# First layer's shift and scale summed feature by feature, among the first products

**Profile.** One profiled execution on the slowest core, in us unless ns is written; L12 is line 12 of the kernel. 1 busy time (PEld: TensorE's weight loads), 2 busy tenths in 40 slices (PEclk: granted clock), 3 DMA queues, 4 the chain that ended last, 5 costly groups with the idle time before them and its releaser, 6 DMA issues. The chain is left out here.

```text
span 1819.5 us, 26567 instructions
## 1 busy us (share of the span) xinstructions
PE 1720.2 (95%) x10286; PEld 1468.6 (81%) x10286; DVE 1346.0 (74%) x2523; ACT 847.7 (47%) x1476; POOL 55.0 (3%) x113
## 2 busy tenths in 40 slices
PE   4899999888999999999999998999998999999997
PEld 3788877676787888877788776988898888999997
DVE  6677874765999999967974577688975445765594
ACT  2623334735544552245553455433344467665541
POOL 0910000000000000000000000000000000000000
PEclk9999999999999999999999999999999999999998
DMA  8343432032222235743553101555455454444442
GB/s 313 119 146 111 137 117 70 1 111 74 93 93 93 94 100 197 245 152 116 165 172 117 46 1 56 200 164 155 156 185 188 134 168 139 140 128 128 151 158 86
DMA packets 65462, 237.45 MB, mean 131 GB/s; under 512 B 7423, under 2 KB 8888, under 8 KB 65080
## 3 DMA queue, kind: packets, MB, share of 16 engines
q1 hardware_dynamic: 63416, 233.13, 39.3%
q10 hardware_dynamic: 1920, 2.63, 0.5%
HBM read 234.41 MB, written 1.05 MB: 129 GB/s over the span
## 5 line engine op out<-in xcount | busy, mean ns | idle before, releaser
L460 PE MATMUL banks<-m,weights_high 128*128 128x256 f32 (+1 forms) x4336 | 1043.7, 334 | 32.0 <-DVE weights_low L496 25.4
L460 PEld LDWEIGHTS banks<-m,weights_high 128*128 128x128 f32 x4336 | 735.8, 191 | 123.4 <-issue 23.7
L460 PE MATMUL banks<-m,weights_low 128*128 128x256 f32 (+1 forms) x2168 | 713.6, 329 | 0.0
L496 DVE TENSOR_TENSOR weights_low<-weight_ring,weights_high 128x1024 fp32r<-128x1024 f32 x293 | 355.5, 1222 | 229.0 <-ACT weights_high L491 228.2
L460 PEld LDWEIGHTS banks<-m,weights_low 128*128 128x128 f32 x2168 | 414.4, 191 | 38.6
L491 ACT ACTIVATE weights_high<-weight_ring 128x1024 fp32r<-128x1024 f32 x293 | 309.1, 1057 | 245.3 <-PE banks L460 167.0
L628 DVE SCALAR_TENSOR_TENSOR m<-m,columns 128x189 f32<-128x189 f32 (+4 forms) x856 | 321.8, 452 | 24.6 <-ACT m L568 24.4
L767 DVE SCALAR_TENSOR_TENSOR m<-weight_ring,m 128x1024 bf16<-128x1024 f32 x184 | 225.1, 1224 | 18.7 <-DMA weight_ring<-in_weights 12.9
L567 ACT ACTIVATE m<-banks,columns 128x512 f32<-128x512 f32 (+1 forms) x120 | 83.2, 694 | 305.8 <-PE banks L460 305.8
L460 PE MATMUL banks<-m,weight_ring 128*128 128x256 f32 x704 | 152.1, 379 | 0.0
L460 PEld LDWEIGHTS banks<-m,weight_ring 128*128 128x128 f32 x704 | 133.7, 190 | 18.1
(11 more groups left out here) (383 smaller groups left out, 1637.2 us busy)
## 6 DMA issues: line engine op xcount, KB each, us to landing
weight_ring<-in_weights SPq DMA_DIRECT2D x433, 512.0 KB, 3.6
x<-in_tokens SPq DMA_DIRECT2D x1, 2048.0 KB, 14.7
m<-in_cmp_w SPq DMA_DIRECT2D x1, 2048.0 KB, 7.4
m<-in_cond SPq DMA_DIRECT2D x2, 512.0 KB, 5.5
out<-x ACTq DMA_DIRECT2D x8, 128.0 KB, 2.0
columns<-in_columns SPq DMA_DIRECT2D x1, 633.0 KB
m<-in_rg_w ACTq DMA_DIRECT2D x1, 512.0 KB, 3.4
m<-in_spatial_w ACTq DMA_DIRECT2D x1, 512.0 KB
```

What stands on the lines that cost most here:

```text
L460: mm = pe.matmul(out, lhsT, rhs, start=p.start and i == 0, stop=p.stop and i == len(passes) - 1)
L496: dve.tensor_tensor(w_lo[:, g % PARTS, :], K.ring[:, PLACE[PRODUCT_BLOCKS[g]] % RING, :], w_hi[:, g % PARTS, :].bitcast(F32), ALU.subtract ...
```

**Old kernel.**

| | before |
|---|---|
| time, median of 3 runs | 1820.94 us (1817.55 to 1822.69) |
| the profiled execution | 1821.2 us, span 1819.5 us |
| TensorE busy | 1720.2 us (95%) |
| VectorE busy | 1346.0 us (74%) |
| ScalarE busy | 847.7 us (47%) |
| VectorE, one modulation instruction (L767), mean | 1224 ns |
| DMA rate over the span | 131 GB/s |

**Task.**

```
mod_l = silu(c) @ mod_w[layer] + mod_b[layer]        # latent tokens
mod_c = silu(c_ctx) @ mod_w[layer] + mod_b[layer]    # context tokens
shift, scale, gate, ... = split(mod, 6, axis=-1)
h = rms_norm(x, norm_mix_g) * (1 + scale) + shift
z = h @ even_w_in
```

**Modification.**

`setup` now does only the shift and the scale of features 0 to 2: three shift blocks on TensorE, three scale blocks on VectorE. The ten blocks of features 3 to 7 move into the first stage of products (`NormaliseFirst`): their five shift blocks, and the scale blocks of features 4 and 6, are summed on TensorE between the products of the features, and the scale blocks of features 3, 5 and 7 on VectorE. ScalarE makes the high part of a feature directly after its scale and shift. The tokens are loaded after the second weight block instead of after the fifth, the columns after the fifth. The squares are written to four buffers in turn (before, two), and `fill` goes from 24 to 12.

```diff
--- before.py
+++ after.py
@@ -97,8 +97,10 @@
 MOD_FIRST = 16
-MOD_PE = 4
-SQUARES_AT = 2
+SHIFT_BLOCKS, SCALE_BLOCKS = range(0, KD), range(KD, 2 * KD)
+EARLY = 3
+SCALE_PE = (4, 6)
+MOD_PE = list(SHIFT_BLOCKS) + [KD + k for k in SCALE_PE]
 MOD_EVEN = 44
 MOD_DOWN = 27
 MOD_ODD = 42
@@ -106,7 +108,8 @@
 DOWN_TOGETHER = 2
 MOD_SSD = 25
-STREAM = spread_among(blocks_of("mod0")[:MOD_PE], blocks_of("mod0")[MOD_PE:MOD_FIRST]) + blocks_of("even_in")[:TOGETHER] \
+STREAM = [k + side for k in range(EARLY) for side in (0, KD)] + blocks_of("even_in")[:TOGETHER] \
+    + [k + side for k in range(EARLY, KD) for side in (0, KD)] \
     + spread_among(blocks_of("mod0")[MOD_FIRST:MOD_EVEN], blocks_of("even_in")[TOGETHER:]) \
     + blocks_of("even_out")[:TOGETHER] + spread_among(blocks_of("mod0")[MOD_EVEN:], blocks_of("even_out")[TOGETHER:]) \
     + blocks_of("up0") + blocks_of("down0")[:DOWN_FIRST] \
@@ -194,7 +197,7 @@
         self.release = {}
         self.parts_ready = []
         self.parts_used = []
-        self.n_product_blocks, self.last_place = 0, MOD_FIRST
+        self.n_product_blocks, self.last_place = 0, 2 * EARLY
         self.pool = [count(f"stage_signal{i}") for i in range(80)]
         self.free = list(self.pool)
         self.issued = 0
@@ -433,6 +436,7 @@
                     for j, it in enumerate(r):
                         p = it.products[k]
                         if prepare and j == 0 and e * len(it.products) + k < prepare.n:
+                            prepare.tensor(pe, k)
                             pe.wait_ge(*prepare.ready.at(e * len(it.products) + k + 1))
                         if it.of_posts and not posts_seen:
                             pe.wait_ge(*posted.at(k + 1))
@@ -726,11 +730,13 @@
         self.K, self.cond = K, cond
         self.unread = K.take(D, dtype=BF16)
         self.turned = K.take(KD, 2)
-        self.planned = K.mod_done.total
+        self.planned, self.n_summed, self.sum_index = K.mod_done.total, 0, {}
     def plan_tensor(self, blocks):
-        for i, b in enumerate(blocks):
-            self.K.release[PLACE[b]] = (self.K.mod_summed.sem, i + 1)
+        for b in blocks:
+            self.n_summed += 1
+            self.sum_index[b] = self.n_summed
+            self.K.release[PLACE[b]] = (self.K.mod_summed.sem, self.n_summed)
     def plan(self, blocks):
         for b in blocks:
@@ -747,12 +753,12 @@
         act.activation(self.turned, self.turned, ACT.Silu).then_inc(*self.K.silued.up())
         act.activation(self.cond, self.cond, ACT.Silu).then_inc(*self.K.silued.up())
-    def sum(self, pe, b):
-        K, j = self.K, b - FIRST_TILE["mod0"] // TPB
+    def sum(self, pe, b, out):
+        K = self.K
         pe.wait_ge(*K.silued.at(1))
         wait_loaded(K, pe, PLACE[b])
         for k in range(KD):
-            mm = pe.matmul(K.bank[:, 0, 2 * j:2 * j + 2], K.ring[:, PLACE[b] % RING, k * P:k * P + P],
+            mm = pe.matmul(out, K.ring[:, PLACE[b] % RING, k * P:k * P + P],
                            self.turned[:, k, :], start=k == 0, stop=k == KD - 1)
         mm.then_inc(*K.mod_summed.up())
@@ -767,13 +773,10 @@
             dve.scalar_tensor_tensor(self.unread, K.ring[:, place % RING, :], 1.0, self.cond[:, c, :],
                                      ALU.mult, ALU.mult, accum_out=K.mod[:, layer, j, c:c + 1]).then_inc(*K.mod_done.up())
-    def take_sums(self, dve, n):
-
-        K = self.K
-        dve.wait_ge(*K.mod_summed.now())
-        m = K.mod[:, 0, 0:n, :]
-        dve.tensor_tensor(m, K.bank[:, 0, 0:2 * n].rearrange("p (j c) -> p j c", c=2), last(K.col("mod_b0", 0, n), 2),
-                          ALU.add)
+    def take_sums(self, dve, j, n, sums):
+
+        m = self.K.mod[:, 0, j:j + n, :]
+        return dve.tensor_tensor(m, sums.rearrange("p (j c) -> p j c", c=2), last(self.K.col("mod_b0", j, n), 2), ALU.add)
     def end(self, dve, blocks):
@@ -864,6 +867,9 @@
             self.place = [self.plain[:, k, :] for k in range(KD)]
         else:
             self.parts = [K.h_parts(self.width, k) for k in range(KD)]
+
+    def tensor(self, pe, k):
+        pass
     def scalar_first(self, act):
         K = self.K
@@ -941,6 +947,79 @@
             dve.tensor_tensor(lo, self.place[k], hi.bitcast(F32), ALU.subtract).then_inc(*self.ready.up())
+class NormaliseFirst(Normalise):
+
+
+    def __init__(self, K, modulator, gain, rows, rstd):
+        Normalise.__init__(self, K, 0, gain, (0, 0, KD), rows, rstd)
+        self.modulator = modulator
+
+    def take(self, rows):
+        Normalise.take(self, rows)
+        self.on_tensor = [[k] + ([KD + k] if k in SCALE_PE else []) for k in range(KD)]
+        self.modulator.plan_tensor([b for k in range(EARLY, KD) for b in self.on_tensor[k]])
+        self.modulator.plan([KD + k for k in range(EARLY, KD) if k not in SCALE_PE])
+        (self.vector_step,) = self.K.counts(1)
+
+    def sums(self, k, b):
+        at = 2 if b >= KD else 0
+        return self.K.bank[:, 4 + k % 4, at:at + 2]
+
+    def tensor(self, pe, k):
+        if EARLY <= k + 1 < KD:
+            for b in self.on_tensor[k + 1]:
+                self.modulator.sum(pe, b, self.sums(k + 1, b))
+
+    def scalar(self, act):
+        K = self.K
+        for k in range(KD):
+            act.wait_ge(*self.scaled.at(max(k + 1, EARLY)))
+            act.wait_ge(*self.normed.at(k + 1))
+            for a, b, which in REGIONS:
+                part = self.place[k][:, a:b]
+                ins = act.activation(part, part, ACT.Identity, bias=K.mod[:, 0, k, which:which + 1],
+                                     scale=self.amp[:, which, k:k + 1])
+            ins.then_inc(*self.whole.up())
+            act.wait_ge(*self.whole.at(k + 1))
+            act.activation(self.parts[k][0], self.place[k], ACT.Copy).then_inc(*self.high.up())
+
+    def gains(self, dve, a, b):
+        K = self.K
+        for which in range(2):
+            ins = dve.scalar_tensor_tensor(self.amp[:, which, a:b], K.mod[:, 0, KD + a:KD + b, which], 1.0,
+                                           K.col(self.gain, a, b - a), ALU.add, ALU.mult)
+        return ins
+
+    def vector_first(self, dve):
+        self.gains(dve, 0, EARLY).then_inc(*self.scaled.up(EARLY))
+        for k in range(EARLY):
+            self.norm(dve, k)
+
+    def modulate(self, dve, k):
+        K, link = self.K, Link(dve, self.vector_step)
+        if k in SCALE_PE:
+            dve.wait_ge(K.mod_summed.sem, self.modulator.sum_index[KD + k])
+            link(self.modulator.take_sums(dve, KD + k, 1, self.sums(k, KD + k)))
+        else:
+            self.modulator.block(dve, PLACE[KD + k], KD + k)
+            dve.wait_ge(*K.mod_done.now())
+            m = K.mod[:, 0, KD + k, :]
+            link(dve.tensor_scalar(m, m, K.col("mod_b0", KD + k), None, ALU.add))
+            dve.wait_ge(K.mod_summed.sem, self.modulator.sum_index[k])
+        self.modulator.take_sums(dve, k, 1, self.sums(k, k))
+        self.gains(dve, k, k + 1).then_inc(*self.scaled.up())
+
+    def vector(self, dve):
+        for k in range(KD):
+            if k + EARLY < KD:
+                self.norm(dve, k + EARLY)
+            hi, lo = self.parts[k]
+            dve.wait_ge(*self.high.at(k + 1))
+            dve.tensor_tensor(lo, self.place[k], hi.bitcast(F32), ALU.subtract).then_inc(*self.ready.up())
+            if EARLY <= k + 2 < KD:
+                self.modulate(dve, k + 2)
+
+
 class SumSquares(Beside):
@@ -952,10 +1031,11 @@
         self.K, self.t0, self.beside = K, t0, beside
         self.squared, self.added, self.summed = K.counts(3)
         if not first:
-            self.place([K.take(T - t0) for _ in range(3 if beside else 2)])
+            self.place([K.take(T - t0) for _ in range(3 if beside else 5)])
     def place(self, rows):
-        self.sq, self.acc = rows[0:2], rows[-1]
+        self.sq, self.acc = rows[:-1], rows[-1]
+        self.n_sq = len(self.sq)
     def borrow(self, rows, finished):
         self.place(rows[0:3])
@@ -965,11 +1045,11 @@
         act.wait_ge(*made)
         if self.beside and k >= 3:
             act.wait_ge(*self.added.at(k - 2))
-        if not self.beside and k >= 2:
-            act.wait_ge(*self.summed.at(k - 1))
+        if not self.beside and k >= self.n_sq:
+            act.wait_ge(*self.summed.at(k - self.n_sq + 1))
         if k == 0:
             act.preload_act_table_set(LOG_EXP)
-        out = self.acc if self.beside and k == 0 else self.sq[k % 2]
+        out = self.acc if self.beside and k == 0 else self.sq[k % self.n_sq]
         act.activation(out, self.K.x[:, k, self.t0:T], ACT.Square).then_inc(*self.squared.up())
     def total(self, pe, squares, start, stop):
@@ -977,7 +1057,7 @@
     def add(self, pe, k):
         pe.wait_ge(*self.squared.at(k + 1))
-        self.total(pe, self.sq[k % 2], k == 0, k == KD - 1).then_inc(*self.summed.up())
+        self.total(pe, self.sq[k % self.n_sq], k == 0, k == KD - 1).then_inc(*self.summed.up())
     def scalar(self, act, item, emptied):
```

(37 more changed lines are left out.)

**Estimate beforehand.** VectorE's twelve blocks were taken to bound the opening stage before the change. The opening gains 15 us and the first stage of products, a serial chain, loses 20: 5 us slower, 1826 us, range 1817 to 1836 us.

**Effect.** The kernel now needs 1.1% more time.

| | before | after |
|---|---|---|
| time, median of 4 runs | 1820.26 us (1817.55 to 1822.69) | 1840.52 us (1833.72 to 1843.02) |
| ratio to before, 95% interval | | 1.0108 (1.0092 to 1.0125) |
| the profiled execution | 1821.2 us, span 1819.5 us | 1833.72 us, span 1831.9 us |
| the opening stage ends | 45.2 us | 30.0 us |
| last product of the first round ends | 69.8 us | 86.8 us |

The kernel became slower by about 20 us.

A forecast was written before the change was run, and what follows sets the result against it.

The forecast's parts named there:

- the chain: First stage of products: each turn serial (products, sums, taking them, normalising and splitting), 45 us against 24.6 before.
- The opening stage: Start of the kernel: with nine VectorE blocks and one TensorE block removed, it ends near 30.2 us, 15 us earlier.
- The work that moved: First stage of products: seven block sums of 1.8 us on TensorE between neighbouring features' products, running beside nothing.
- the hand-over to the next stage: End of the opening stage: counted with the table load, squares and sums that bring its end near 30.2 us.
- the price of products and sums in this chain: First stage of products, each turn: products 2.04 us per feature, sums 1.8 us for one block or 3.6 us.
- a fall of the clock: TensorE in the first stage of products: should its clock fall in the gaps, slower still, near 1835 us.

**Why the prediction was wrong: the chain was right, the clock was left out of it.**

The kernel was predicted at 1826 us (1817 to 1836) and took 1840.5 us. Its direction held; the size did not.

The main cause, stated outright: the ten shift and scale blocks that moved into the first stage of products form a serial chain with them, and the sums of seven of them on TensorE, matmuls with two columns moving, let TensorE's granted clock fall, so that the products of features 2 to 5 took 3.6 to 4.0 us each instead of 2.04 us. The opening stage gained 15.2 us (it ended at 30.0 instead of 45.2 us); the stage up to the end of the first round of products grew by 32.1 us, from 24.6 to 56.8 us. Of these, 22.1 us are the chain, nearly as forecast, and 10.1 us are the clock, which the forecast left out.

Point by point:

- The opening stage was said to end near 30.2 us. It ended at 30.0 us. VectorE's twelve blocks had set its end before, and the sums of squares and two block sums behind the tokens set it now. That the number fits so closely is in part luck: the sums of squares took 8.4 instead of the 9.4 us that were assumed, the tokens landed 0.4 us earlier than estimated, and the hand-over to the next stage took 1.4 us, where the forecast had 0.2 us.
- The work that moved was said to run beside nothing: VectorE takes the sums of the feature after next before it makes the next feature ready, and TensorE makes these sums only behind the products. That holds. With 128 instead of two columns moving in the sums, and the waits as they were, the granted clock stayed at 0.99 to 1.00 from 40 to 70 us and the turns took 5.8, 7.8, 5.9 and 7.2 us (from the sum at 42.89 us to those at 48.73, 56.52, 62.42 and 69.58 us), where 5.9, 7.7, 5.9 and 7.0 us had been forecast. The stage took 46.7 us, the forecast was 45; the 1.4 us that the forecast had too little for the first two features are products at the lower clock behind the shorter fill. Against the 24.6 us of before, 13.3 us are the seven sums, 7.6 us the waits and 2.1 us slower products, less 1.0 us by which the first products start earlier. Where VectorE took the sums one feature later, the waits of TensorE between features were gone and the round ended at 75.8 instead of 86.8 us.
- The step that failed is the price of products and sums in this chain: 2.04 us per feature and 1.8 us per block, both read where the clock was up. In the changed kernel the products of features 2 to 5 took 3.6, 4.0, 3.8 and 4.0 us, and the last single sum 3.4 us, at a granted clock of 0.50 to 0.58 where it was read. The same turns took 7.2, 9.7, 7.8 and 8.9 us. Over the round the products took 27.0 us where 16.3 us had been forecast, and the sums 15.1 us where 12.6 us had been. This is the term that was mis-sized. The prediction named a fall of the clock as a way to 1835 us, but put it down to the waits and left it out of the sum, and the kernel is 5.5 us slower than even that.
- What lets the clock fall: not the waits alone. With the same waits and 128-column sums it stayed up. (The values moved changed along with the number of columns, and no run separates the two.) Nor are waits needed: without them, TensorE busy for every microsecond from 40 to 70 us, it fell to 0.53 from 60 to 70 us behind two-column sums. Waits have a part in it all the same: with matmuls of 128 columns on constants filling them, the products of features 2 and 4 took 2.2 instead of 3.6 and 3.8 us, and with one matmul instead of eight per sum and the waits left in, the granted clock was 0.53 from 50 to 60 us. The Trainium skill, TensorE: Matmul & The Clock Gate, section "What's actually happening", puts it so: "the default state is throttled, and activity releases the throttle". The traces agree at the start of the stage: the first two products took 1.22 us behind 12 matmuls on constants and a wait, and 0.71 us behind 24 without one. The run without waits adds that an engine shown as busy throughout can still fall to the lower level.
- The fill of 12 instead of 24 matmuls is not the cause: with 24 the kernel took 1836.6 us and the round ended at 88.9 us, 57.1 us behind the start of the stage, the clock at 0.50 from 50 to 60 us.

The account of the stage: 32.1 us more, of which 22.1 us are the chain (46.7 us with 128-column sums less the 24.6 us of before) and 10.1 us are the clock (56.8 less 46.7): the products took 8.3 us more and the sums 1.8 us more, while the waits were the same. Take away the 15.2 us of the opening, and 17 us are left, which the trace shows at the end of the round. At the medians the loss is 20 us; the 3 us between are not settled, as only one execution of the changed kernel has a trace, and it is the fastest.

**What to carry to other kernels.**

Work moved off one stage to stand "beside" the next does not run beside it where the two engines wait for each other in every turn: write down, for each turn, who waits for whom, and let the consumer take a result one turn later than it is made. Here that alone brought 1840.5 down to 1827.5 us, though not below the 1819.9 us of before: the seven sums still stand on TensorE's path. A price of TensorE is good only for the clock at which it was read: when narrow matmuls, or waits, are put between wide ones, price the wide ones at either level and see whether the sum turns on it.

**What was not expected of the hardware.**

With groups of two-column matmuls (1.8 us for one block at the upper clock, 3.6 us for two) between the products, the granted clock fell to 0.53 (60 to 70 us) in a stream of matmuls without a gap. Matmuls of 128 columns cost almost the same, 1.95 instead of 1.84 us for a block sum, and with them the clock stayed at 0.99 to 1.00. In either sum TensorE's weight loads were busy all the time (1.60 of 1.60 us inside the sum of feature 3), so it is likely that they, and not the columns, set the pace.
